# Attention scores of three heads as full-row matmuls, three projections moved to the border, one merge load moved ahead

## The chip, the cores and the metric

The kernel runs on the 8 cores of one Trainium2 chip, one launch, one batch element per core, with no traffic between cores. The time is the device time of the slowest core in microseconds (us), median of the runs.

A core has TensorE (PE: matmuls, and PEld for its weight loads), VectorE (DVE), ScalarE (ACT), GpSimd (POOL) and SyncE (SP). SP and POOL issue the DMAs. Each engine runs its own list of instructions in order and waits on semaphores for the others.

## The reference, cut to what matters

A decoder block: SwiGLU, then retention and differential attention side by side, merged by gates, then SwiGLU. The change is in the attention and at its two borders.

```python
def diff_attention(q, k, v, lam):          # q, k: (B, 8 heads, 2 maps, S, 64)
    slopes = jnp.exp2(-8.0 * (jnp.arange(H, dtype=jnp.float32) + 1.0) / H)
    ...
        bias = -slopes[:, None, None] * dist
        s = jnp.einsum('bhmqd,bhmkd->bhmqk', qb, k) * scale + bias[None, :, None]
        s = jnp.where(dist >= 0, s, -jnp.inf)
        p = jax.nn.softmax(s, axis=-1)
        a = p[:, :, 0] - lam * p[:, :, 1]
        return jnp.einsum('bhqk,bhkd->bhqd', a, v)
...
y = gates[:, :, 0] * y_ret + gates[:, :, 1] * y_diff
x = x + mod[:, 1, 2][:, None, :] * (y @ w_out[l])
```

D_MODEL is 1024, SEQ 2048; 4 retention heads in chunks of 128 tokens, 8 attention heads with two maps (m = 0, 1) of 64 dimensions each.

## The kernel before

The order of all work is written out by hand, one function per engine and stage (`pe_ret`, `dve_ret`, `pe_diff`, `act_diff`, ...).

**Retention** (to about 1014 us) runs 64 chunks q. In the last four (q = 60 to 63) PE has no retention projection left and does the 12 projections of attention head 0 in their place, three a chunk: Q, K, V of one block of 512 tokens, `pe_diff_proj(0, i)`, i = 3 block + part. DVE copies each out of PSUM (`dve_diff_evac`, semaphore d_ev), between the updates of the retention state. The retention's results go through DVE's product (L1017, semaphore r_gtd), a DMA transpose of SP (L1102) and a store to memory.

**Attention** (about 1014 to 1471 us). Each head is 40 units (query block of 512, key tile of 128), two units a step, 20 steps (p counts steps). A unit is: scores of both maps (`pe_diff_scores`, two PSUM banks), a mask on diagonal units (L1307; there the scores are 512, 384, 256, 128 columns wide), Exp on ScalarE (L1379, semaphore d_exp), P V (L1322) into accumulators, whose normaliser is a column of ones. After a query block DVE normalises (L1405, L1407, semaphore d_oall) and POOL scales (semaphore d_nrm). Scores of unit g wait for Exp of unit g - 2.

In the first three heads (N_EXT = 3) ALiBi comes from six extra rows of Q and K (`d_XQ`, `d_XK`, the rest of their 64 rows cleared by POOL), in heads 3 to 7 from the bias of Exp. The two maps stand in partitions 0 to 63 and 64 to 127 of one tile, and their matmuls of 64 rows are issued as a pair, which PE runs side by side:

```python
    for m in range(2):
        i = pe.matmul(banks[m][:, off:512], lhsT=t.d_K[k][half[m], kk], rhs=t.d_Q[k][half[m], q], start=True,
                      stop=j < 0 and h >= N_EXT)
```

The projections of the following heads are spread over a head's steps: `PIECES` is a list of pieces (one projection each, 8 row chunks), with step, place (MID or POST P V) and how many of the 8 chunks. They all write bank 7, so each waits for DVE's copy of the one before. A head has 11 pieces, the last 7. Head h has its tiles in set (h + 1) % 2.

**The merge** begins with gates (L1516, from the normalised input at hand), then retention's half 0 (`m_g0`, loaded long before) and half 1 (`m_g1`), both L1529, then the attention part (`m_din`, L1545). SP loads m_g1 and m_din (L1490, L1499) after the last head's output is transposed. POOL loads 2.5 MB of weights for the next quarter at the same time.

Of the kernel before, what the change touches and what calls it, by code (L numbers as in the profile page):

```python
# [14 lines left out]
S = 2048  # L15
# [959 lines left out]
def act_ret(act, t, s):  # L975
    for q in range(4):
        act_ret_proj(act, t, s, q)
    for q in range(64):
        n = q % 16
        if n != 15:  # L980
            u = R_UPD[q]
            act.wait_ge(s.r_kt, u + 1)
            if u >= 2:
                act.wait_ge(s.r_kv, u - 1)
            gam = 1.0 - 2.0 ** (-5 - q // 16)
            act.activation(out=t.r_k2[u % 2][:, :], in_=t.psT6[:, 0:256], func=AF.Copy,
                           scale=float(gam ** 128)).then_inc(s.r_k2, 1)
# [12 lines left out]

# [93 lines left out]
def sp_ret(sp, d, t, s):  # L1094
    for b in range(16):
        h, tb = divmod(b, 4)
        if b >= 2:
            sp.wait_ge(s.rsp[b % 2], 16 * (b // 2))
        for c in range(4):
            q = 4 * b + c  # L1100
            sp.wait_ge(s.r_gtd, q + 1)
            sp.dma_start_transpose(out=t.r_gst[b % 2][:, :, c * 128:(c + 1) * 128],  # L1102
                                   in_=t.r_gtd[q % 2][:, :]).then_inc(s.r_tg[q % 2], 16)
        for k in range(2):
            sp.wait_ge(s.r_tg[k], 16 * (2 * b + 2))
        sp.dma_start(out=d.ret_sp[tb, :, h * 4:(h + 1) * 4, :], in_=t.r_gst[b % 2][:, :, :]).then_inc(s.rsp[b % 2], 16)
        if b == 14:
            sp.wait_ge(s.d_z, 3)
            sp_diff_ali(sp, d, t, s, 0)

# [31 lines left out]
               [(9, POST, 4), (10, MID, 4)]]  # L1142


def pieces_at(p, where):

    h, step = divmod(p, NS)
    if h > 7:
        return []
    out = []  # L1150
    for n, parts in enumerate(PIECES if h < 7 else PIECES_LAST):
        lo = 0
        for at, place, count in parts:
# [22 lines left out]


def pool_diff_clear(pool, t, s, k):
    pool.memset(t.d_XQ[k][:, :], 0.0).then_inc(s.d_z, 1)
    pool.memset(t.d_XK[k][:, :], 0.0).then_inc(s.d_z, 1)  # L1180
    pool.memset(t.d_V[k][:, :, 128:129], 1.0).then_inc(s.d_z, 1)


# [42 lines left out]
def sp_diff(sp, d, t, s):  # L1226
# [20 lines left out]
def pe_diff_proj(pe, t, s, h, i, lo=0, hi=8):  # L1247
# [32 lines left out]
def pe_diff_scores(pe, t, s, g):  # L1280
# [52 lines left out]
def pe_diff(pe, t, s):  # L1333
    for p in range(8 * NS + 1):
# [62 lines left out]


# [33 lines left out]
def dve_diff(dve, t, s):  # L1432
# [47 lines left out]
def sp_merge(sp, d, t, s):  # L1480
# [366 lines left out]
def memory(nc):  # L1847
# [74 lines left out]
    t.d_Q, t.d_K, t.d_XQ, t.d_XK = [], [], [], []  # L1922
    for k, place in enumerate((f, spare)):
        t.d_Q.append(place(f"d_Q{k}", [128, S], BF16))
        t.d_K.append(place(f"d_K{k}", [128, S], BF16))
        t.d_XQ.append(place(f"d_XQ{k}", [128, S], BF16))
        t.d_XK.append(place(f"d_XK{k}", [128, S], BF16))
# [159 lines left out]
```

## Time and profile before

| | |
|---|---|
| time, median of 3 runs | 2370.6 us (2370.59 to 2370.62) |
| the profiled execution: its own time | 2371.3 us |
| its span, slowest core (core 3) | 2369.8 us |
| spans of the 8 cores | 2361.6 to 2369.8 us |
| mean granted TensorE clock of the cores | 0.974 to 0.981 |
| PE / DVE / ACT / POOL busy | 95% / 42% / 35% / 14% |
| border to attention, last retention matmul to first piece of full pace | 1013.7 to 1030.0 us |
| attention to start of merge | to 1470.9 us |

Busy times are read with care: PE counts as busy while a matmul is in its pipeline, so its rows overlap, and the distance between the starts of two rows says what one costs. A line of a timeline merges neighbouring instructions of one form (x8 is eight of them). A releaser in brackets is the work whose end let the engine go on.

### The profile page before, as it was taken

The page shows a single profiled execution, that of the slowest core. Times are in us where ns is not written, and L with a number is a line of the kernel's source. Part 1 is how long each engine was busy: PE and PEld are TensorE (multiplying, and loading weights), DVE is VectorE, ACT ScalarE, POOL GpSimd, SP SyncE. Part 2 cuts the span into 40 slices and gives each one's busy share as a digit, 9 for nine tenths or more (in the row PEclk, how much of TensorE's full clock was granted, in tenths as well). Part 3 has the DMA queues.
Part 4 walks back from the last instruction along what each step waited for, and adds up shares of the span by engine and source line. Part 5 has one row for each costly group of instructions (what it writes and reads, how often), then busy time and mean ns, then how long its engine had stood idle before and what let it go on. Part 6 is the DMA issues. An engine that isn't in the chain of part 4 may idle for free.

```text
span 2369.8 us, 38360 instructions; the slowest of 8 cores (2361.6 to 2369.8 us)
## 1 busy us (share of the span) xinstructions
PE 2250.6 (95%) x13632; PEld 1109.6 (47%) x13632; DVE 1005.2 (42%) x1714; ACT 823.6 (35%) x1183; POOL 332.3 (14%) x337
## 2 busy tenths in 40 slices
PE   4899999998999999989999999899999999999986
PEld 3444444443444444445556565344444444444433
DVE  3423142446566666643343333222237342245255
ACT  4410101135444444346567776111115301110222
POOL 1100000122011111222223323000012000000011
PEclk6899999999999999999999999999999999999988
DMA  9855543741025523212222214988750224231002
GB/s 225 117 83 78 72 67 59 107 54 18 21 46 85 85 56 52 50 56 34 33 33 33 38 29 65 232 198 210 213 143 9 40 33 71 36 54 19 1 28 115
DMA packets 183655, 177.59 MB, mean 75 GB/s; under 512 B 81512, under 2 KB 162408, under 8 KB 178864
## 3 DMA queue, kind: packets, MB, share of 16 engines
q0 software_dynamic: 111088, 85.01, 26.8%
q1 hardware_dynamic: 72384, 90.13, 12.9%
q8 instruction: 116, 1.90, 0.3%
q14 instruction: 67, 0.55, 0.1%
HBM read 226.56 MB, written 20.97 MB: 104 GB/s over the span
## 4 chain that ended last, share of the span: by engine, by line
PE 87%; DVE 5%; DMA 3%; issue 2%; POOL 1%; ACT 1%; DVEq 0%; POOLq 0%; SPq 0%; ACTq 0%
PE psum L587 13%; PE psum L559 12%; PE psum L565 12%; PE psum L894 9%; PE psum L1322 5%; PE psum L1529 5%; PE psum L891 4%; PE psum L1516 4%; PE psum L1265 4%; PE psum L1292 3%; PE psum L1269 2%; PE psum L1545 2%; PE psum L1580 2%; DMA xs<-x 2%; PE psum L430 1%
## 5 line engine op out<-in xcount | busy, mean ns | idle before, releaser
L559 PE MATMUL psum<-hT,wA 128*128 128x512 bf16 x1408 | 334.1, 380 | 6.6 <-DVE hT L253 3.3
L617 ACT ACTIVATE sa<-psum 128x512 bf16<-128x512 f32 x176 | 104.7, 596 | 671.3 <-PE psum L559 671.3
L565 PE MATMUL psum<-hT,wA 128*128 128x512 bf16 x1408 | 332.6, 379 | 0.0
L627 DVE TENSOR_TENSOR actb<-psum,sa 128x512 bf16<-128x512 f32 x176 | 121.4, 691 | 475.9 <-PE psum L565 465.6
L587 PE MATMUL psum<-actb,wB 128*128 128x512 bf16 x1408 | 321.1, 388 | 2.0 <-DVE actb L627 2.0
L636 DVE SCALAR_TENSOR_TENSOR xT<-psum,gatef,xT 128x512 f32<-128x512 f32 x256 | 191.8, 750 | 128.1 <-PE psum L587 114.2
L587 PEld LDWEIGHTS psum<-actb,wB 128*128 128x128 bf16 x1408 | 139.9, 100 | 180.7 <-issue 27.7
L1379 ACT ACTIVATE d_P<-psum,abias 128x1024 bf16<-128x1024 f32 x200 | 194.2, 986 | 73.2 <-PE psum L1307 37.2
L559 PEld LDWEIGHTS psum<-hT,wA 128*128 128x128 bf16 x1408 | 136.9, 98 | 172.0 <-issue 10.3
L565 PEld LDWEIGHTS psum<-hT,wA 128*128 128x128 bf16 x1408 | 137.8, 98 | 166.4 <-issue 0.5
L1322 PE MATMUL psum<-d_V,d_P 128*128 128x129 bf16 x2176 | 178.0, 222 | 4.3 <-DVE d_oall L1407 4.1
L1322 PEld LDWEIGHTS psum<-d_V,d_P 128*128 128x128 bf16 x2176 | 136.4, 98 | 59.5 <-issue 41.5
L1265 PE MATMUL psum<-hT,wB 128*128 128x512 bf16 x512 | 143.2, 384 | 2.7 <-DVE d_Q L1395 1.7
L1379 ACT ACTIVATE d_P<-psum 128x1024 bf16<-128x1024 f32 (+1 forms) x120 | 106.9, 896 | 73.9 <-PE psum L1296 41.2
L1040 DVE SCALAR_TENSOR_TENSOR r_R<-r_R,psum 128x512 f32<-128x512 f32 x120 | 82.0, 683 | 111.5 <-PE psum L947 111.5
L894 PE MATMUL psum<-wA,hT 128*128 128x512 bf16 x512 | 122.6, 383 | 4.2 <-ACT r_v L959 4.2
L1529 PE MATMUL psum<-m_g,wA 128*128 128x512 bf16 x512 | 114.6, 382 | 10.6 <-DMA m_g<-ret_sp 10.6
L1292 PE MATMUL psum<-d_Q,d_K 64*128 64x512 bf16 (+3 forms) x640 | 115.2, 356 | 6.8 <-ACT d_P L1379 3.7
L891 PE MATMUL psum<-hT,wA 128*128 128x512 bf16 x512 | 121.0, 379 | 0.0
L1595 ACT ACTIVATE m_s<-psum 128x512 f32<-128x512 f32 x64 | 38.1, 597 | 237.5 <-DVE m_y L1631 185.0
L1621 DVE TENSOR_TENSOR m_s<-psum,m_s 128x512 f32<-128x512 f32 x32 | 22.1, 692 | 194.7 <-PE psum L1529 194.7
L861 POOL TENSOR_TENSOR r_mv<-r_mv,nhalf 128x1 f32<-128x1 f32 x64 | 47.3, 739 | 380.7 <-DVE r_mv L1055 380.7
(151 smaller groups left out, 2664.3 us busy)
## 6 DMA issues: line engine op xcount, KB each, us to landing
m_g<-ret_sp SPq DMA_DIRECT2D x32, 1024.0 KB, 5.5
wA<-w_ffn_in POOLq DMA_DIRECT2D x20, 1024.0 KB, 15.9
wC<-w_cond POOLq DMA_DIRECT2D x14, 1024.0 KB, 9.2
wB<-w_ffn_out POOLq DMA_DIRECT2D x10, 1024.0 KB, 15.1
m_din<-diff_sp SPq DMA_DIRECT2D x12, 768.0 KB, 8.1
xs<-x SPq DMA_DIRECT2D x16, 512.0 KB, 11.5
ret_sp<-r_gst SPq DMA_DIRECT2D x16, 512.0 KB, 2.7
out<-ost SPq DMA_DIRECT2D x16, 512.0 KB, 2.7
```

The lines of the kernel that those rows point to most:

```text
L559: a = pe.matmul(pa[:, :], lhsT=wa[:, kc, ft * 128:(ft + 1) * 128], rhs=t.hT[:, kc, tsl(tb)], start=kc == 0, stop=kc == KC - 1)
L565: b = pe.matmul(pb[:, :], lhsT=wb[:, kc, ft * 128:(ft + 1) * 128], rhs=t.hT[:, kc, tsl(tb)], start=kc == 0, stop=kc == KC - 1)
L587: o = pe.matmul(po[:, :], lhsT=wo[:, ft, dc * 128:(dc + 1) * 128], rhs=t.actb[q % 2][:, ft, tsl(tb)], start=(q, ft) == terms[0], stop=(q, ...
L627: dve.tensor_tensor(out=t.actb[c % 2][:, ft, tsl(tb)], in0=t.ps[2 + n % 2][:, :], in1=t.sa[n % 2][:, :], op=ALU.mult).then_inc(s.f_act[i], 1)
L636: dve.scalar_tensor_tensor(out=t.xT[:, dc, tsl(tb)], in0=t.ps[OUT_BANK[m]][:, :], scalar=t.gatef[:, i * 8 + dc:i * 8 + dc + 1], in1=t.xT[: ...
L891: i = pe.matmul(r_bank(t, p)[:, :], lhsT=w[:, kc, cc * 128:(cc + 1) * 128], rhs=t.hT[:, kc, tsl(tb)], start=kc == 0, stop=kc == KC - 1)
L894: i = pe.matmul(r_bank(t, p)[:, :], lhsT=t.hT[:, kc, tok], rhs=(wv if part == 1 else wg)[:, kc, :], start=kc == 0, stop=kc == KC - 1)
L1265: m = pe.matmul(bank[:, :], lhsT=w[:, kc, :], rhs=t.hT[:, kc, tsl(tb)], start=kc == 0, stop=kc == KC - 1)
L1292: i = pe.matmul(banks[m][:, off:512], lhsT=t.d_K[k][half[m], kk], rhs=t.d_Q[k][half[m], q], start=True, stop=j < 0 and h >= N_EXT)
L1322: i = pe.matmul(acc(t, slot, 129), lhsT=t.d_P[g % 4][:, m, j * 128:(j + 1) * 128], rhs=t.d_V[qkv_set(h)][:, kt, 0:129], start=kt == 0 and ...
L1379: act.activation(out=t.d_P[g % 4][:, :, off:512], in_=t.psum[:, 1024 * (g % 2):1024 * (g % 2 + 1)].rearrange("p (m c) -> p m c", m=2)[:, : ...
L1529: i = pe.matmul(t.ps[4 + yc][:, :], lhsT=wro[:, half * 8 + kc, yc * 128:(yc + 1) * 128], rhs=src[:, kc, :], start=half == 0 and kc == 0, s ...
```

## The change

1. Heads 0 to 2 have a tile per map: map 0 in rows 0 to 63 of tile 0 with the six extension rows behind it (64 to 69), map 1 in rows 64 to 127 of tile 1 with its six in rows 0 to 5 and zeros up to 63. A map's scores are one matmul of 70 or 128 rows, in place of one of 64 and one of 64. Heads 3 to 7 keep the pair. DVE copies each Q and K projection of these heads in two halves.
2. The first three projections of head 1 (`EARLY`) are done in step 0, into banks 7, 4 and 5; heads 0 to 2 have ten pieces for eleven. DVE copies them after the last retention product.
3. The four extension loads of head 0 stand ahead of the transpose of chunk 59. ScalarE does a one-column Exp ahead of its last two retention instructions, so that its table is loaded there. DVE's wait for POOL's clears in step 1 is gone.
4. The first load of m_g1 stands ahead of the last transpose, and waits for the last P V alone.

```diff
+    act.activation(out=t.xvar[:, 0:1], in_=t.eps[:, 0:1], func=AF.Exp)
     act_ret_e2(act, t, s, 62)
     act_ret_e2(act, t, s, 63)
...
+            if q == 59:
+                sp.wait_ge(s.d_z, 3)
+                sp_diff_ali(sp, d, t, s, 0)
             sp.wait_ge(s.r_gtd, q + 1)
...
-        if b == 14:
-            sp.wait_ge(s.d_z, 3)
-            sp_diff_ali(sp, d, t, s, 0)
...
+EARLY = 3
+HEAD_GROUPS = [PIECES[:7] + PIECES[8:]] * 3 + [PIECES] * 4 + [PIECES_LAST]
...
+def proj_bank(t, h, i):
+
+    if h == 0:
+        return t.ps[i % 2]
+    return t.ps[(7, 4, 5)[i]] if h == 1 and i < EARLY else t.ps[7]
...
-    pool.memset(t.d_XQ[k][:, :], 0.0).then_inc(s.d_z, 1)
-    pool.memset(t.d_XK[k][:, :], 0.0).then_inc(s.d_z, 1)
+    pool.memset(t.d_Q[k][1][0:64, :], 0.0).then_inc(s.d_z, 1)
+    pool.memset(t.d_K[k][1][0:64, :], 0.0).then_inc(s.d_z, 1)
...
+            if e == 31:
+                sp.wait_ge(s.d_pv, 8 * NU)
+                sp.dma_start(out=t.m_g1[:, :, :], in_=d.ret_sp[0, :, 8:16, :]).then_inc(s.m_gi[1], 16)
             sp.wait_ge(s.d_nrm, e + 1)
...
     for m in range(2):
-        i = pe.matmul(banks[m][:, off:512], lhsT=t.d_K[k][half[m], kk], rhs=t.d_Q[k][half[m], q], start=True,
-                      stop=j < 0 and h >= N_EXT)
-    if h < N_EXT:
-        for m in range(2):
-            i = pe.matmul(banks[m][:, off:512], lhsT=t.d_XK[k][half[m], kk], rhs=t.d_XQ[k][half[m], q], start=False,
-                          stop=j < 0)
+        if h < N_EXT:
+            r, tile = (slice(0, 70), slice(0, 128))[m], m
+        else:
+            r, tile = (slice(0, 64), slice(64, 128))[m], 0
+        i = pe.matmul(t.ps[2 * (g % 2) + m][:, off:512], lhsT=k_set[tile][r, kk], rhs=q_set[tile][r, q], start=True, stop=j < 0)
...
         if p == 0:
+            pe_diff_proj(pe, t, s, 1, 0)
             pe.wait_ge(s.r_osb, 64)
         pe_diff_pieces(pe, t, s, p, MID)
         if p == 1:
-            pe.wait_ge(s.r_R, 240)
+            pe.wait_ge(s.d_ev, 12 + EARLY)
...
+        if p == 0:
+            pe_diff_proj(pe, t, s, 1, 1)
+            pe_diff_proj(pe, t, s, 1, 2)
...
-        dve.tensor_copy(out=t.d_K[k][:, tsl(tb)], in_=bank[:, :]).then_inc(s.d_ev, 1)
+        if h < N_EXT:
+            dve.tensor_copy(out=t.d_K[k][0][0:64, tsl(tb)], in_=bank[0:64, :])
+            dve.tensor_copy(out=t.d_K[k][1][64:128, tsl(tb)], in_=bank[64:128, :]).then_inc(s.d_ev, 1)
...
-        if p == 1:
-            dve.wait_ge(s.d_z, 6)
+        if p == 0:
+            dve.wait_ge(s.r_gtd, 64)
+            for i in range(EARLY):
+                dve_diff_evac(dve, t, s, 1, i)
```

PE at the border, before, from the first scores of head 0 on (wB_49 holds head 1's weights; L1292 and L1296 are scores, L1307 masks, L1265 the Q or K part of a projection, L1322 P V):

```order
L1292 MATMUL psum<-d_Q_138,d_K_139 128x512 x2
L1296 MATMUL psum<-d_XQ_140,d_XK_141 128x512 x2
L1307 MATMUL psum<-umask,idb 128x128 x2
L1292 MATMUL psum<-d_Q_138,d_K_139 128x384 x2
L1296 MATMUL psum<-d_XQ_140,d_XK_141 128x384 x2
L1307 MATMUL psum<-umask,idb 128x128 x2
L1265 MATMUL psum<-hT,wB_49 128x512 x4
L1292 MATMUL psum<-d_Q_138,d_K_139 128x256 x2
```

The same place of the change (L1314 scores, L1324 masks, L1285 and L1289 the projections):

```order
L1314 MATMUL psum<-d_Q_138,d_K_140 128x512
L1314 MATMUL psum<-d_Q_139,d_K_141 128x512
L1324 MATMUL psum<-umask,idb 128x128 x2
L1285 MATMUL psum<-hT,wB_49 128x512 x8
L1314 MATMUL psum<-d_Q_138,d_K_140 128x384
L1314 MATMUL psum<-d_Q_139,d_K_141 128x384
L1324 MATMUL psum<-umask,idb 128x128 x2
L1285 MATMUL psum<-hT,wB_49 128x512 x8
L1289 MATMUL psum<-wB_49,hT 128x128 x32
L1285 MATMUL psum<-hT,wB_49 128x512 x4
L1314 MATMUL psum<-d_Q_138,d_K_140 128x256
L1314 MATMUL psum<-d_Q_139,d_K_141 128x256
```

Three whole projections now stand between the scores of units 0, 1 and 2, and a unit's scores are two instructions for four.

DVE at the border, before, from the last retention products on:

```order
L1017 TENSOR_TENSOR r_gtd_119<-r_nbf_127,r_sg_112 128x512
L1017 TENSOR_TENSOR r_gtd_120<-r_nbf_128,r_sg_112 128x512
L1436 MEMSET psum 128x130
L1395 TENSOR_SCALAR d_Q_134<-psum 128x512
L1405 RECIPROCAL d_rr<-psum 128x9
```

The same place of the change:

```order
L1018 TENSOR_TENSOR r_gtd_119<-r_nbf_127,r_sg_112 128x512
L1018 TENSOR_TENSOR r_gtd_120<-r_nbf_128,r_sg_112 128x512
L1465 MEMSET psum 128x130
L1420 TENSOR_SCALAR d_Q_134<-psum 64x512
L1421 TENSOR_SCALAR d_Q_135<-psum 64x512
L1415 CAST d_K_136<-psum 64x512
L1416 CAST d_K_137<-psum 64x512
L1411 CAST d_V_144<-psum 128x4x128
L1420 TENSOR_SCALAR d_Q_134<-psum 64x512
L1421 TENSOR_SCALAR d_Q_135<-psum 64x512
L1434 RECIPROCAL d_rr<-psum 128x9
```

The five copies of the early projections stand behind the last retention product. Each copy of a Q or K projection is two rows; so it is in the four last retention chunks too, where each has one Q, one K and one V copy.

SP at the end of the attention, before (L1238 transposes, L1490 is m_g1, L1499 m_din, L1222 the last head's store, L1488 the next m_g0):

```order
L1238 DMA_TRANSPOSE d_dst_132<-d_n_150 128x4x128
L1238 DMA_TRANSPOSE d_dst_132<-d_n_151 128x4x128
L1490 DMA m_g_157<-ret_sp 128x4096
L1499 DMA m_din<-diff_sp 128x3072
L1222 DMA diff_sp<-d_dst_132 128x4x512
```

The same place of the change:

```order
L1256 DMA_TRANSPOSE d_dst_132<-d_n_150 128x4x128
L1252 DMA m_g_157<-ret_sp 128x4096
L1256 DMA_TRANSPOSE d_dst_132<-d_n_151 128x4x128
L1530 DMA m_din<-diff_sp 128x3072
L1237 DMA diff_sp<-d_dst_132 128x4x512
```

The load of m_g1 moved ahead of the last transpose.

## Rows read from the trace of the kernel before

**Rows 1.** Page of the profile, part 1: busy us, share of the span, instructions.

```profile
PE 2250.6 (95%) x13632; PEld 1109.6 (47%) x13632; DVE 1005.2 (42%) x1714; ACT 823.6 (35%) x1183; POOL 332.3 (14%) x337
```

**Rows 2.** Stretches: length, busy us (instructions) by engine, granted clock, DMA share, GB/s.

```profile
1018.00:1020.00 2.00, 2.00 (x8) 0.65 (x6) 1.17 (x7) 0.81 (x1) 0.75 (x1) 0.50 0.00 0
...
1160.00:1200.00 40.00, 40.00 (x426) 21.89 (x425) 12.41 (x19) 24.70 (x26) 9.98 (x10) 1.00 0.20 23
...
1360.00:1400.00 40.00, 38.92 (x419) 24.02 (x415) 16.75 (x26) 27.31 (x30) 10.07 (x10) 1.00 0.31 44
```

**Rows 3.** Timeline of PE in head 0: start, length, line, operation.

```profile
1069.01 0.63 PE L1322 MATMUL psum<-d_V,d_P 128*128 128x129 bf16 x8
1069.47 0.38 PE L1265 MATMUL psum<-hT,wB 128*128 128x512 bf16 x1
1069.79 0.39 PE L1292 MATMUL psum<-d_Q,d_K 64*128 64x512 bf16 x2
1070.01 0.38 PE L1296 MATMUL psum<-d_XQ,d_XK 64*128 64x512 bf16 x2
1070.32 0.60 PE L1265 MATMUL psum<-hT,wB 128*128 128x512 bf16 x2
...
1071.85 0.63 PE L1322 MATMUL psum<-d_V,d_P 128*128 128x129 bf16 x8
```

**Rows 4.** The same steps of head 3, whose scores are paired without extension rows.

```profile
1244.21 0.62 PE L1322 MATMUL psum<-d_V,d_P 128*128 128x129 bf16 x8
...
1246.62 0.62 PE L1322 MATMUL psum<-d_V,d_P 128*128 128x129 bf16 x8
```

**Rows 5.** First scores after the starts of heads 1, 3 and 4 (PE).

```profile
1083.04 0.39 PE L1292 MATMUL psum<-d_Q,d_K 64*128 64x512 bf16 x2
...
1202.80 0.39 PE L1292 MATMUL psum<-d_Q,d_K 64*128 64x512 bf16 x2
...
1257.28 0.39 PE L1292 MATMUL psum<-d_Q,d_K 64*128 64x512 bf16 x2
```

**Rows 6.** Waits of PE in heads 3 to 7: us in total, times, longest.

```profile
PE psum L1322 <- DVE d_oall L1407: 4.1, 6, 1.0
PE psum L1269 <- DVE d_K L1393: 1.3, 5, 0.4
```

**Rows 7.** Timeline of PE at the border; in brackets idle us before, and releaser.

```profile
1015.21 0.39 PE L1292 MATMUL psum<-d_Q,d_K 64*128 64x512 bf16 x2 [1.52 <-DMA d_XK<-c_kx]
...
1018.35 1.91 PE L1265 MATMUL psum<-hT,wB 128*128 128x512 bf16 x4
1023.45 0.29 PE L1292 MATMUL psum<-d_Q,d_K 64*128 64x256 bf16 x2 [3.18 <-ACT d_P L1379]
...
1030.01 1.02 PE L1265 MATMUL psum<-hT,wB 128*128 128x512 bf16 x4 [0.71 <-DVE d_Q L1395]
```

**Rows 8.** Timeline of DVE at the border.

```profile
1010.27 0.68 DVE L1395 TENSOR_SCALAR d_Q<-psum 128x512 bf16<-128x512 f32 x1
1010.87 0.68 DVE L1393 CAST d_K<-psum 128x512 bf16<-128x512 f32 x1
...
1022.25 0.17 DVE L1436 MEMSET psum<- 128x130 f32 x1
...
1034.10 0.69 DVE L1420 TENSOR_TENSOR d_oall<-d_o 128x512 f32<-128x512 f32 x1
1034.89 0.69 DVE L1426 TENSOR_REDUCE d_ss<-d_oall 128x4 f32<-128x512 f32 x1
```

**Rows 9.** Timeline at the start of the merge: PE, then SP's queue.

```profile
1492.00 4.95 PE L1529 MATMUL psum<-m_g,wA 128*128 128x512 bf16 x16 [10.61 <-DMA m_g<-ret_sp]
...
1480.73 0.41 SPq L1490 DMA_DIRECT2D m_g<-ret_sp  x1
```

**Rows 10.** DMA issues, size each, median us to landing: page, then 1479 to 1500.

```profile
m_g<-ret_sp SPq DMA_DIRECT2D x32, 1024.0 KB, 5.5
...
m_din<-diff_sp SPq DMA_DIRECT2D x1, 768.0 KB, 14.3
```

More of the change, by code:

```diff
@@ L1150, in pieces_at @@
     out = []
-    for n, parts in enumerate(PIECES if h < 7 else PIECES_LAST):
+    done = 12 + EARLY + sum(len(groups) for groups in HEAD_GROUPS[:h])
+    for n, parts in enumerate(HEAD_GROUPS[h]):
         lo = 0
@@ L1154, in pieces_at @@
             if (at, place) == (step, where):
-                out.append(divmod(12 + len(PIECES) * h + n, 12) + (lo, lo + count))
+                out.append(divmod(done + n, 12) + (lo, lo + count))
             lo += count
     return out
+def proj_bank(t, h, i):
+    if h == 0:
+        return t.ps[i % 2]
+    return t.ps[(7, 4, 5)[i]] if h == 1 and i < EARLY else t.ps[7]
 def epi_at(p):
@@ L1213, in sp_diff_ali @@
     k = qkv_set(h)
-    for m in range(2):
-        sp.dma_start(out=t.d_XQ[k][64 * m:64 * m + 6, :], in_=d.qx[h]).then_inc(s.d_ali[h % 2], 16)
-        sp.dma_start(out=t.d_XK[k][64 * m:64 * m + 6, :], in_=d.kx[h]).then_inc(s.d_ali[h % 2], 16)
+    sp.dma_start(out=t.d_Q[k][0][64:70, :], in_=d.qx[h]).then_inc(s.d_ali[h % 2], 16)
+    sp.dma_start(out=t.d_K[k][0][64:70, :], in_=d.kx[h]).then_inc(s.d_ali[h % 2], 16)
+    sp.dma_start(out=t.d_Q[k][1][0:6, :], in_=d.qx[h]).then_inc(s.d_ali[h % 2], 16)
+    sp.dma_start(out=t.d_K[k][1][0:6, :], in_=d.kx[h]).then_inc(s.d_ali[h % 2], 16)
 def sp_diff_spill(sp, d, t, s, h):
@@ L1257, in pe_diff_proj @@
             r_wait_proj(pe, s, 190 + i)
+    elif lo == 0 and h == 1 and 0 < i < EARLY:
+        pe.wait_ge(s.r_R, 240)
     elif lo == 0:
         pe.wait_ge(s.d_ev, 12 * h + i)
-    bank = t.ps[i % 2 if h == 0 else 7]
+    bank = proj_bank(t, h, i)
     tb, part = divmod(i, 3)
@@ L1286, in pe_diff_scores @@
         pe.wait_ge(s.d_exp, g - 1)
-    k = qkv_set(h)
-    banks = [t.ps[2 * (g % 2) + m] for m in range(2)]
-    half = [slice(0, 64), slice(64, 128)]
+    q_set, k_set = t.d_Q[qkv_set(h)], t.d_K[qkv_set(h)]
     q, kk = slice(qb * 512 + off, (qb + 1) * 512), tsl(kt, 128)
     for m in range(2):
-        i = pe.matmul(banks[m][:, off:512], lhsT=t.d_K[k][half[m], kk], rhs=t.d_Q[k][half[m], q], start=True,
-                      stop=j < 0 and h >= N_EXT)
-    if h < N_EXT:
-        for m in range(2):
-            i = pe.matmul(banks[m][:, off:512], lhsT=t.d_XK[k][half[m], kk], rhs=t.d_XQ[k][half[m], q], start=False,
-                          stop=j < 0)
+        if h < N_EXT:
[3 more added lines that the diff above has]
+        i = pe.matmul(t.ps[2 * (g % 2) + m][:, off:512], lhsT=k_set[tile][r, kk], rhs=q_set[tile][r, q], start=True, stop=j < 0)
     if j < 0:
@@ L1386, in dve_diff_evac @@
     dve.wait_ge(s.d_pj, 12 * h + i + 1)
-    bank = t.ps[i % 2 if h == 0 else 7]
+    bank = proj_bank(t, h, i)
     tb, part = divmod(i, 3)
@@ L1392, in dve_diff_evac @@
     elif part == 1:
-        dve.tensor_copy(out=t.d_K[k][:, tsl(tb)], in_=bank[:, :]).then_inc(s.d_ev, 1)
+        if h < N_EXT:
+            dve.tensor_copy(out=t.d_K[k][0][0:64, tsl(tb)], in_=bank[0:64, :])
+            dve.tensor_copy(out=t.d_K[k][1][64:128, tsl(tb)], in_=bank[64:128, :]).then_inc(s.d_ev, 1)
+        else:
+            dve.tensor_copy(out=t.d_K[k][0][:, tsl(tb)], in_=bank[:, :]).then_inc(s.d_ev, 1)
+    elif h < N_EXT:
+        dve.tensor_scalar(out=t.d_Q[k][0][0:64, tsl(tb)], in0=bank[0:64, :], scalar1=0.125, scalar2=None, op0=ALU.mult)
+        dve.tensor_scalar(out=t.d_Q[k][1][64:128, tsl(tb)], in0=bank[64:128, :], scalar1=0.125, scalar2=None,
+                          op0=ALU.mult).then_inc(s.d_ev, 1)
     else:
-        dve.tensor_scalar(out=t.d_Q[k][:, tsl(tb)], in0=bank[:, :], scalar1=0.125, scalar2=None,
+        dve.tensor_scalar(out=t.d_Q[k][0][:, tsl(tb)], in0=bank[:, :], scalar1=0.125, scalar2=None,
                           op0=ALU.mult).then_inc(s.d_ev, 1)
@@ L1489, in sp_merge @@
             sp.wait_ge(s.m_pr, 2 * k)
-        sp.dma_start(out=t.m_g1[:, :, :], in_=d.ret_sp[tb, :, 8:16, :]).then_inc(s.m_gi[1], 16)
+            sp.dma_start(out=t.m_g1[:, :, :], in_=d.ret_sp[tb, :, 8:16, :]).then_inc(s.m_gi[1], 16)
         if k:
@@ L1921, in memory @@
     spare = Arena(nc, t.wA1, t.wA1 + 16384)
-    t.d_Q, t.d_K, t.d_XQ, t.d_XK = [], [], [], []
+    t.d_Q, t.d_K = [], []
     for k, place in enumerate((f, spare)):
[L1924 to L1927, printed above, removed]
+        t.d_Q.append([place(f"d_Q{k}{m}", [128, S], BF16) for m in range(2)])
+        t.d_K.append([place(f"d_K{k}{m}", [128, S], BF16) for m in range(2)])
     last_P = f("d_P3", [128, 2, 512], BF16)
```

## The prediction

> **What bounds the kernel now.** I read the page's busy times first: TensorE (PE) is busy 95% of the span [rows 1]. Then the table of stretches. In heads 0 to 2 of the attention PE is busy 40.0 of 40 us, with ScalarE at 24.7; in heads 3 and later it idles about 1.1 of 40 [rows 2]. So early heads are PE's own work, and a us taken from PE there is a us of the end, until another engine is as slow. The head starts say the same: heads 1 and 2 take (1202.80 - 1083.04)/2 = 59.9 us each, head 3 takes 54.5 [rows 5], though it has as many projections, masks and P V. Two stretches are not PE's: the border from retention to attention, where PE waits four times for others [rows 7], and the start of the merge, where it waits 10.6 us for a load [rows 9].
>
> **Part 1: scores as full rows.** The timeline of one step in head 0 [rows 3] has one unit's scores as two paired instructions of 64 rows (L1292) and two of the extension (L1296). Two paired ones advance 0.22 us, what one full 512-column matmul takes (L1265 x2 lasts 0.22 longer than x1). But going in costs extra: from the single L1265 at 1069.47 to the pair is 0.32, not 0.22. Going out too: from 1070.01 to 1070.32 is 0.31. A unit thus costs 0.32 + 0.22 + 0.31 less the 0.22 of the L1265 = 0.63 to 0.64. After, two full matmuls: 2 x 0.216 = 0.43. Saved: 0.21 us a unit, the narrow diagonal units too, since the extra belongs to the change between paired and full. Check: the two units of rows 3 take 2.84 (1069.01 to 1071.85); less 2 x 0.21 that is 2.42, and head 3 does the same step with one pair a unit in 2.41 [rows 4], where the pair's two halves save what its entry and exit cost.
> Whether 70 rows (64 + 6) count as full is shown by no row. Bounds: nothing saved (a change at 70 rows costs what it costs at 64), or all 0.21. I take all, as the instruction goes beyond 64 rows.
> The Trainium skill (TensorEngine Tiling (Array Packing), Available Configurations) lists row tiles of 128, 64 and 32 alone, which puts 70 rows in the 128 mode, and under Key Properties it has a change of mode drain the engine. The gaps at 1069.79 and 1070.32 agree. Its Theoretical Speedup, up to 2x for 64 rows, would argue against full rows: by it a pair costs 0.22 and the two pairs 0.43, so the change would gain nothing; the row has 0.64.
> 40 units a head give 8.5 us; head 0's first six are in the border sum, so 34 x 0.21 = 7.2 there.
>
> **Part 2: three projections leave heads 0 to 2.** A projection is 8 x 0.216 = 1.73 us; each of these heads has one fewer: 5.2 in all.
>
> **Part 3: what PE waits for once it is quicker.** A step then has head 3's pace, so head 3's waits appear: 1.5 us a head from the 1.1 in 40 [rows 2], mostly P V waiting for the normaliser's read of the accumulators (L1407, 6 waits, 4.1 us) and a projection for the copy of the one before it in the single bank 7 [rows 6]. 1.3 + 1.5 + 1.5 = 4.3.
> The copies of Q and K are now two, of 64 partitions, each with the same 512 columns, so as long as one of 128: 0.68. The second adds 0.60 if the two overlap as d_Q and d_K do (1010.27, 1010.87), or 0.79 if it starts like a dependent one (1034.10, 1034.89) [rows 8]. I take 0.70.
> The Trainium skill (VectorE: DVE Perf Modes, Two Vector instructions with no wait between them) says that an instruction whose operands start in another quadrant of partitions is held until all earlier ones have finished; halves at partitions 0 and 64 are such a case, and so is what follows. By it the second half adds near 0.79 or more, and the sum below is some 2 us larger. No row of this kernel shows it.
> In a head, PE has two P V groups and one unit's scores (0.46 + 0.43 + 0.46 = 1.35) between a piece's last matmul and the next piece. One copy with a hand-over at either side (0.15 each, a little above the 0.10 of rows 8) is 1.0; two are 1.7. So PE waits 0.35 for each split copy. Head 0 makes six (head 1's parts 4, 6, 7, 9, 10 and head 2's first Q), head 1 seven, head 2 none: 2.1 + 2.4 = 4.5.
> Heads: head 0 -7.2 - 1.7 + 1.3 + 2.1 = -5.5; head 1 -8.5 - 1.7 + 1.5 + 2.4 = -6.3; head 2 -8.5 - 1.7 + 1.5 = -8.7. Sum **-20.5**.
>
> **Part 4: the border.** In the last four retention chunks DVE is the chain: PE's V projection waits for the copy of Q, then DVE waits for that projection. The Q copy's second half lies on it four times: 4 x 0.7 = 2.8. K's second half lies beside the 32 matmuls and costs nothing. DVE's last retention product, just ahead of the memset at 1022.25, ends near 1025.05; with the memset 1025.25. Then come five copies of head 1's early parts, which wait in DVE's order behind that product though PE has computed them: 5 x 0.7 = 3.5, to 1028.75. PE has by then done its three projections (wide gaps in rows 7 hold their 5.2 us) and stands at the fourth one's wait for the third copy. It goes on at 1028.9. To the piece that started at 1030.01 before, it has: two half pieces 1.73, P V 20 x 0.057 = 1.14, scores of four units 0.22 + 0.11 + 0.43 + 0.43, masks 0.22: 4.3, so 1033.2. The clock is at half in 1018 to 1020 after short gaps [rows 2], where four matmuls take 1.91 instead of 1.02 [rows 7]; after a gap of some 4.5 us I add 1.0. Border **+4.2**, ends +2 and +6.
> Moves that cost nothing: the four extension loads ahead of chunk 59's transpose remove the 1.52 wait at 1015.21, but DVE's chain sets the time now. Of the SP queue only that transpose stands behind them, and its input comes later than they are issued. The early table load of ScalarE makes Exp ready sooner (PE waited 3.18 at 1023.45), but PE now stands at the copies. What is late next is DVE. If the copies were free, the Exp wait would come back first. The clears of 64 rows are as long as before and DVE no longer waits for them (0.71 at 1030.01).
>
> **Part 5: merge load.** m_g1 was issued at 1480.73, behind the last head's normalised output, and PE waited from 1481.4 to 1492.0 [rows 9]. Now it is issued at the last P V, 48 matmuls of 0.216 ahead of 1481.4, so near 1471.0, into a free queue, and is there after 5.5 us [rows 10]. PE runs on through 16 x 0.216 to 1484.8 and then needs m_din, whose issue still waits for the last head's normalised output and stands behind its transpose, near 1480.7. It took 14.3 us with 1024 KB ahead of it [rows 10]. That queue carried 1024 KB in 11.1 us beside the weight loads of POOL; at this rate 768 KB take 8.3, so it lands at 1489.0. Bounds: 1486.2 (5.5 us), 1495.5 (as before). PE then needs 3.45 plus 1.35 of half clock, as in the 4.95 at 1492.00: 1493.8, against 1496.8 + 3.45 = 1500.2 before. **-6.4**, ends -0.5 and -10.
>
> **Sum.** -20.5 + 4.2 - 6.4 = -22.7. The profiled execution took 2371.3 (span 2369.8 and 1.5 around it), so 2348.6; the median shown is 0.7 lower, 2370.6: **2348**. A difference under 0.2% (4.7 us) can't be told from none here.
>
> **Rivals.**
> - *The waits of part 3 don't arise* (DVE has time enough): -8.8 more, less 1 for other small waits: 2340. For it: DVE is busy a third of the time. Against: rows 6.
> - *The merge gains nothing*: m_din stays bound by POOL's loads and lands at 1495.5: 2353 to 2354. For it: 2.5 MB of weights share the engines. Against: it was behind 1024 KB of its own queue.
> - *Full rows don't remove the gaps*: 70 rows change the mode as 64 do. Then heads give -5.2 and the split copies, now hidden in a slower PE, about +2: 2371 - 3 + 4 - 6 = 2366, no measurable change.
> - *Slower*: the 70-row matmul costs a drain in and out (0.20) and its weights load in the open (0.10). 117 units x 0.30 = 35 against the 22.7: 2383. It decides from 0.20 us a unit on. Against: full matmuls between others show no gap at all in rows 3.
>
> **Chances.** Forecast 0.62 (own range 2342 to 2354), waits absent 0.12, merge nothing 0.13, gaps stay 0.08, slower 0.05. The range 2337 to 2358 holds the first three but for their edges. Faster 0.88, same 0.07, slower 0.05.
>
> **What would show it.** Right: heads 1 and 2 at 52 us each; P V to scores without a gap, a unit's scores at 0.43; L1407 and copies among PE's releasers in heads 0 to 2; five copies in a row on DVE after the memset, with PE idle some 4 us; the merge wait moved from m_g to m_din, near 4 us. Wrong: gaps of 0.10 around the 70-row matmuls, an Exp wait in the heads, m_din landing 14 us after issue, or the retention cycle unchanged at the split copies.

## The result and the profile after

The changed kernel takes 2364.4 us (median of 10 runs), before 2370.6: ratio 0.9973, 95% interval 0.9964 to 0.9982. By the medians it is 6.2 us faster (6.4 by the ratio) where 22.7 were forecast, outside the range of 2337 to 2358. Some executions of every kernel run slower on one half of the chip; all ratios here leave them out. Its profiled execution took 2364.7 with a span of 2363.2 on core 0.

The page, part 1, of the kernel after (columns as in [rows 1]):

```profile
PE 2212.5 (94%) x13165; PEld 1121.2 (47%) x13392; DVE 1022.3 (43%) x1738; ACT 823.6 (35%) x1184; POOL 332.9 (14%) x337
```

PE lost 38 us of busy time and the span only 6.6. Busy time counts a matmul as long as it is in the pipeline, so the end cannot be read from it. The table of stretches on core 0 (columns as in [rows 2]) shows where PE stands still:

```profile
1060.00:1080.00 20.00, 15.32 (x172) 11.17 (x172) 7.33 (x11) 12.59 (x14) 5.99 (x6) 0.96 0.19 21
1080.00:1120.00 40.00, 27.56 (x272) 19.29 (x278) 15.38 (x23) 16.47 (x21) 6.66 (x6) 0.85 0.30 40
1120.00:1160.00 40.00, 38.52 (x418) 27.79 (x422) 18.67 (x29) 29.32 (x33) 10.40 (x11) 1.00 0.26 27
1160.00:1200.00 40.00, 38.82 (x419) 27.94 (x426) 15.46 (x25) 27.55 (x31) 14.85 (x14) 1.00 0.25 31
```

From 1120 on PE is at the pace of the later heads in [rows 2]. In 1080 to 1120 it has 272 instructions where 418 are normal, and the granted clock falls to 0.85. The waits of PE from 1030 to 1560 on core 0 (us in total, times, longest) give the reason in their first row:

```profile
PE psum L1285 <- DMA wB<-w_in: 12.4, 1, 12.4
PE psum L1576 <- DMA m_din<-diff_sp: 7.2, 1, 7.2
PE psum L1285 <- DVE d_V L1411: 7.0, 6, 4.9
PE psum L1339 <- DVE d_oall L1436: 6.3, 8, 1.9
```

A load of projection weights is the longest wait, and before the change PE had no such wait. PE's timeline (start, length, line, operation; in brackets idle us before, and releaser), a unit of scores with its P V, then the stop:

```profile
1070.06 0.60 PE L1314 MATMUL psum<-d_Q,d_K 70*128 70x512 bf16 x2
1070.50 0.61 PE L1339 MATMUL psum<-d_V,d_P 128*128 128x129 bf16 x8
...
1088.21 0.58 PE L1285 MATMUL psum<-hT,wB 128*128 128x512 bf16 x1 [12.42 <-DMA wB<-w_in]
1088.59 1.06 PE L1314 MATMUL psum<-d_Q,d_K 70*128 70x512 bf16 x2
```

A unit's scores advance 0.44 (1070.06 to 1070.50) with no gap on either side: part 1's saving is real. Then PE stands until 1088.21, before head 2's first Q projection. Behind it a pair lasts 1.06 for 0.60: the granted clock is 0.50 from 1088 to 1092, the lower level of 1.2 GHz. POOL's timeline around the issue of those weights, and its row among the DMA issues (KB each, median us from issue to landing; three issues of one head):

```profile
1073.55 1.27 POOL L1214 TENSOR_TENSOR d_n<-d_o,sublnB 128x512 bf16<-128x512 f32 x1 [0.20 <-POOL d_o L1208]
1074.76 2.73 POOL L1188 DMA_DIRECT2D wB<-w_in  x3
```

```profile
wB<-w_in POOLq DMA_DIRECT2D x3, 256.0 KB, 9.8
```

POOL issues head 2's weights after it has normalised query block 2 of head 0 (`if qb == 2`), at 1074.76. Before the change it did so at 1072.3 (core 3), and nobody needed them until step 2 of head 1, at 1089.9. Now heads 0 to 2 have ten pieces and head 1's first three projections lie at the border, so head 2's first projection stands in step 16 of head 0. PE reaches it at 1075.8, one us after the issue begins.

To compare kernels I use one event in each head: the start of the normaliser's first read of a group (`d_oall<-psum`). "Chunk" is from one V copy to the next in the last retention chunks, "border" from the last V copy to the first read, head 0 from there to the fourth read, and so on. "Head 0" thus leaves out what stands ahead of its first read. All on core 0, in us:

| kernel | chunk | border | head 0 | head 1 | head 2 | head 3 |
|---|---|---|---|---|---|---|
| before | 7.70 | 16.9 | 55.2 | 59.9 | 59.4 | 54.5 |
| after | 8.41 | 19.7 | 62.1 | 54.8 | 51.4 | 54.1 |

Heads 1 and 2 gave 5.1 and 8.0, head 0 lost 6.9. The border cost 2.8 (2.5 between the medians of the cores) and the four chunks another 2.8. The stop differs by core: 7.8 to 12.4 us, and head 0 takes 58.1 to 62.1.

The border on DVE:

```profile
1008.51 0.69 DVE L1411 CAST d_V<-psum 128x512 bf16<-128x512 f32 x1 [0.78 <-PE psum L1289]
...
1013.34 0.67 DVE L1420 TENSOR_SCALAR d_Q<-psum 64x512 bf16<-64x512 f32 x1
1014.02 0.69 DVE L1421 TENSOR_SCALAR d_Q<-psum 64x512 bf16<-64x512 f32 x1
1014.75 0.68 DVE L1415 CAST d_K<-psum 64x512 bf16<-64x512 f32 x1
1015.45 0.69 DVE L1416 CAST d_K<-psum 64x512 bf16<-64x512 f32 x1
1016.92 0.69 DVE L1411 CAST d_V<-psum 128x512 bf16<-128x512 f32 x1 [0.78 <-PE psum L1289]
...
1025.64 0.17 DVE L1465 MEMSET psum<- 128x130 f32 x1
1025.79 0.68 DVE L1420 TENSOR_SCALAR d_Q<-psum 64x512 bf16<-64x512 f32 x1
...
1028.64 0.69 DVE L1411 CAST d_V<-psum 128x512 bf16<-128x512 f32 x1
```

The V copies stand 8.41 apart, 0.71 more than before. The second Q half starts 0.68 after the first, where whole copies in [rows 8] are 0.60 apart. After the memset stand five copies, to 1029.3 (forecast 1028.75). PE at the same place, and at the start of the merge:

```profile
1022.98 1.95 PE L1289 MATMUL psum<-wB,hT 128*128 128x128 bf16 x32
...
1029.86 1.49 PE L1285 MATMUL psum<-hT,wB 128*128 128x512 bf16 x3 [4.92 <-DVE d_V L1411]
...
1476.68 7.07 PE L1560 MATMUL psum<-m_g,wA 128*128 128x512 bf16 x31
1491.00 2.72 PE L1576 MATMUL psum<-m_din,wA 128*128 128x512 bf16 x6 [7.25 <-DMA m_din<-diff_sp]
```

The wait for the copies is 4.92, the 10.61 for m_g of [rows 9] is gone, and 7.25 for m_din stand in its place (core 0 itself had waited 11.1 for m_g). SP's queue there:

```profile
1469.90 0.34 SPq L1252 DMA_DIRECT2D m_g<-ret_sp  x1
1478.63 1.19 SPq L1256 DMA_TRANSPOSE d_dst<-d_n  x1
1480.08 0.36 SPq L1530 DMA_DIRECT2D m_din<-diff_sp  x1
```

From the last normaliser read to the first matmul of the second merge step it is now 23.4 to 27.9 us over the cores, before 27.6 to 30.4.

### The profile page after: what moved, and what is told of

It reads as the page before. It is cut to its first block, busy times and chain, and to the rows that moved or that the text cites. A ratio compares the mean times of both kernels' runs of the same rounds, so it can differ in the third digit from the quotient of the medians.

```text
span 2363.2 us, 37679 instructions; the slowest of 8 cores (2352.5 to 2363.2 us)
## 1 busy us (share of the span) xinstructions
PE 2212.5 (94%) x13165; PEld 1121.2 (47%) x13392; DVE 1022.3 (43%) x1738; ACT 823.6 (35%) x1184; POOL 332.9 (14%) x337
## 4 chain that ended last, share of the span: by engine, by line
PE 83%; DVE 6%; DMA 4%; issue 3%; POOL 2%; ACT 1%; DVEq 0%; POOLq 0%; SPq 0%; ACTq 0%
PE psum L587 13%; PE psum L559 12%; PE psum L565 12%; PE psum L894 9%; PE psum L1560 4%; PE psum L1547 4%; PE psum L891 4%; PE psum L1339 4%; PE psum L1285 3%; PE psum L1314 3%; PE psum L1576 2%; PE psum L1289 2%; DMA xs<-x 2%; PE psum L1611 2%; PE psum L430 1%
## 5 line engine op out<-in xcount | busy, mean ns | idle before, releaser
L1285 PE MATMUL psum<-hT,wB 128*128 128x512 bf16 x472 | 132.9, 385 | 24.3 <-DMA wB<-w_in 12.4
L1314 PE MATMUL psum<-d_Q,d_K 64*128 64x512 bf16 (+10 forms) x623 | 133.0, 353 | 3.2 <-ACT d_P L1400 0.5
```

What stands on the lines that cost most here:

```text
L1285: m = pe.matmul(bank[:, :], lhsT=w[:, kc, :], rhs=t.hT[:, kc, tsl(tb)], start=kc == 0, stop=kc == KC - 1)
L1314: i = pe.matmul(t.ps[2 * (g % 2) + m][:, off:512], lhsT=k_set[tile][r, kk], rhs=q_set[tile][r, q], start=True, stop=j < 0)
```

## The experiments

Kernels are compared by their ratios to the kernel before, which took 2372 to 2374 us in these runs; differences in us are ratios times 2370.6, and one between two kernels carries both intervals.

Theory A: the loss is the weight load's place; the rest of the forecast holds. Rival B: the stop hides other costs of the change (split copies, border), and without it little comes back.

**1. The load earlier** (of the kernel after). POOL issues head 2's weights after query block 0 of head 0.

```diff
-            if qb == 2 and h + 2 < 8:
+            if qb == (2 if h else 0) and h + 2 < 8:
```

> The changed kernel with one edit: POOL issues the weight load of head 2 after query block 0 of head 0 instead of after block 2. Theory A (the change brought head 2's first projection forward to step 16 of head 0, right behind that load's issue, and PE's 12.4 us wait for wB plus the half clock behind it is what the forecast lacked): 13 to 16 us less than the change, 2348 to 2352, and no wait for wB in the trace. Theory B (DVE's copies and accumulator reads limit heads 0 to 2, the wait for the load only stood in front of other waits): at most 4 us less, 2360 or more, with the idle time of heads 0 to 2 now released by DVE.

Ratio to before 0.9925 [0.9902, 0.9947], or 2352.8: 11.4 us less than the kernel after by the ratios. Head 0 lost 14.5 on core 0, whose stop had been the longest. POOL's issue, the stretch that had been empty, and PE's waits from 1030 to 1190:

```profile
1045.98 2.72 POOL L1188 DMA_DIRECT2D wB<-w_in  x3
```

```profile
1080.00:1120.00 40.00, 35.94 (x393) 25.67 (x391) 21.60 (x34) 23.70 (x29) 9.95 (x9) 1.00 0.14 27
```

```profile
PE psum L1339 <- DVE d_oall L1436: 2.5, 2, 1.9
PE psum L1285 <- DVE d_Q L1421: 2.5, 4, 1.0
PE psum L1289 <- DVE d_K L1416: 1.8, 4, 0.9
```

The weight wait is gone and the clock back at 1.00 (2.4 GHz). The copies' waits stay where they were (in the kernel after 2.6, 2.8 and 1.8). Theory A holds, as B's 2360 lies outside the interval of 2347 to 2358; the gain of 11.4 falls short of the 13 to 16 that A said.

**2. Parts alone.** Three kernels. Merge load alone is the kernel before with this (and without the same load at its old place in the first merge step):

```diff
             e = 4 * h + qb
+            if e == 31:
+                sp.wait_ge(s.d_pv, 8 * NU)
+                sp.dma_start(out=t.m_g1[:, :, :], in_=d.ret_sp[0, :, 8:16, :]).then_inc(s.m_gi[1], 16)
             sp.wait_ge(s.d_nrm, e + 1)
```

> The kernel before with the merge load alone moved ahead of the last transpose. Theory A (the load's wait is replaced by one for m_din, which lands some 10 us after its issue): 3 to 5 us less than before, 2366 to 2367.5, with a wait of 6 to 7 us at the first m_din matmul. Theory B (m_din lands 8 us after its issue, as forecast): 6.4 less, 2364. Theory C (POOL's weight loads share the engines and nothing is gained): 2370 to 2371.

Without the border's projections is the kernel after with this (and without the three projections in step 0):

```diff
-EARLY = 3
-HEAD_GROUPS = [PIECES[:7] + PIECES[8:]] * 3 + [PIECES] * 4 + [PIECES_LAST]
+EARLY = 0
+HEAD_GROUPS = [PIECES] * 7 + [PIECES_LAST]
```

> The changed kernel without the move to the border (EARLY = 0, heads 0 to 2 with eleven pieces, the third projection's banks and waits as before); full rows, early extension and table loads and the merge load stay. Theory A (the late weight load comes from the move alone): no wait for wB, the three projections (5.2 us) are back in the heads, the border is some 5 us shorter, so 2349 to 2353, about what the early load gives. Theory B (DVE limits): 2360 or more.

Full rows and split copies only is that kernel, less the merge load, the extension loads and the one-column Exp at their new places.

> The kernel before with full rows for heads 0 to 2 and the split copies they need, nothing else of the change. If a unit's scores cost 0.21 us less (120 units, 25 us), head 3's waits appear (4.3), the split copies cost 0.35 each in the heads (4.5) and 0.7 to 0.8 four times at the end of retention (3): 13 us less than before, 2357. If the gaps at the change of row mode stay with 70 rows: 3 to 7 us more than before, 2374 to 2378. If the waits for the copies are hidden: 2352.

| kernel | ratio [95%] | chunk | border | head 0 | head 1 | head 2 |
|---|---|---|---|---|---|---|
| load earlier | 0.9925 [0.9902, 0.9947] | 8.40 | 19.1 | 47.6 | 54.7 | 51.5 |
| merge load alone | 0.9987 [0.9976, 0.9997] | | | | | |
| no border projections | 0.9955 [0.9927, 0.9983] | 8.40 | 16.2 | 50.6 | 56.4 | 54.3 |
| full rows only | 0.9957 [0.9943, 0.9970] | 8.41 | 15.9 | 51.2 | 56.4 | 54.3 |

The merge load alone gives 3.1 us (0.7 to 5.7 by its interval), half of the forecast's 6.4. The longest wait on its slowest core, where the cores have 5.4 to 8.5:

```profile
PE psum L1548 <- DMA m_din<-diff_sp: 8.4, 1, 8.4
```

The kernel without the border's projections has no wait for weights, but it missed its expectation of 2349 to 2353: its ratio makes 2359.9, with an interval of 2353 to 2367. Against it the load earlier has 7.5 us less in heads 0 to 2 (161.3 to 153.8) and 2.9 more at the border of core 0 (3.8 between the medians of the cores), so the border projections are worth some 4 to 5; the two ratios are 7 us apart, with intervals that overlap. Taken out of the kernel after, they take the stop with them, which is why that kernel came out no slower than the change (the intervals overlap). Full rows alone: heads 161.9 for 174.5, less 12.6, chunks +2.8, border -1.0; that is -10.8, and measured -10.2. Between the last two rows stand the extension loads, the early table load and the merge load; their ratios cannot be told apart.

**3. What the second copies cost.** Two kernels from the two sides. One copy (the load earlier, and rows 0 to 63 of Q and K not copied; map 0's scores read tile 1, so the attention of heads 0 to 2 is not computed, though the matmuls are the same):

```diff
-            dve.tensor_copy(out=t.d_K[k][0][0:64, tsl(tb)], in_=bank[0:64, :])
...
-            r, tile = (slice(0, 70), slice(0, 128))[m], m
+            r, tile = (slice(0, 70), slice(0, 128))[m], 1
```

> The kernel with head 2's weights loaded early (2353), with one copy of 64 partitions for each Q and K projection of heads 0 to 2 in place of two: the copy of map 0's Q and K is left out, and map 0's scores read map 1's tile, so the attention of these heads is not computed, while the matmuls are the same. It prices the split. Forecast's sizes: 2.8 at the end of retention, 1.4 at the border, 4.5 in the heads, 8 to 9 in all, 2344. If DVE is what limits heads 0 to 2 more widely (L1436 makes PE wait 6.9 us there): 12 or more, 2340 or less, with heads 1 and 2 at 50 us each. If the split is mostly hidden: under 4.

Ratio 0.9878 [0.9862, 0.9893]: 11.1 us less than the load earlier. Chunk 7.83, heads 0 to 2 45.5, 51.7 and 51.4, so 2.1 and 3.0 less in the two heads that copy, and 2.3 in the chunks. The border's median over the cores goes from 19.7 to 16.6, 3.0 less, so that 10.4 of the 11.1 are found. PE's waits in 1030 to 1190 (slowest core):

```profile
PE psum L1339 <- DVE d_oall L1434: 2.4, 3, 0.9
PE psum L1285 <- DVE d_Q L1419: 0.8, 2, 0.7
```

The border is not the same on all cores: 19.2 on cores 0 and 6, 18.1 on core 3, 16.3 to 16.8 on the other five. PE at the end of its wait for the copies, on core 0 and then on core 2:

```profile
1027.10 1.49 PE L1285 MATMUL psum<-hT,wB 128*128 128x512 bf16 x3 [3.48 <-DVE d_V L1411]
1029.02 1.91 PE L1285 MATMUL psum<-hT,wB 128*128 128x512 bf16 x4
```

```profile
1028.36 1.02 PE L1285 MATMUL psum<-hT,wB 128*128 128x512 bf16 x4 [3.08 <-DVE d_V L1411]
```

On core 0 four matmuls behind the wait take 1.91 us (granted clock 0.50 in 1028 to 1032), on core 2 1.02 (clock 1.00). The three cores with the long border are the three whose clock falls to 0.50 behind this wait. So a part of what the copies cost at the border is the clock and not the wait.

This kernel also shows what makes the second half start late. Its Q copy and its K copy both have 64 partitions, and both lie in rows 64 to 127 (DVE, core 0):

```profile
1012.36 0.69 DVE L1419 TENSOR_SCALAR d_Q<-psum 64x512 bf16<-64x512 f32 x1
1012.97 0.69 DVE L1415 CAST d_K<-psum 64x512 bf16<-64x512 f32 x1
```

They start 0.61 apart, as two whole copies do. In the kernel after, the second Q half (rows 64 to 127, at 1014.02) starts 0.68 behind the first, and the first K half (rows 0 to 63 again, and from another bank, at 1014.75) 0.73 behind that. So what takes the overlap away is the change of rows, not the size of 64 partitions and not the shared bank.

Split only (the kernel before, each Q and K copy of heads 0 to 2 in halves into the old tile; the K copy is shown):

```diff
-        dve.tensor_copy(out=t.d_K[k][:, tsl(tb)], in_=bank[:, :]).then_inc(s.d_ev, 1)
+            dve.tensor_copy(out=t.d_K[k][0:64, tsl(tb)], in_=bank[0:64, :])
+            dve.tensor_copy(out=t.d_K[k][64:128, tsl(tb)], in_=bank[64:128, :]).then_inc(s.d_ev, 1)
```

> The kernel before, paired scores and all, with only its Q and K copies of heads 0 to 2 made in two halves. Forecast's sizes: 0.7 four times in the last retention chunks, 2.8 to 3.2 us, and in the heads less than the 4.5 of the quick kernel, since PE has 0.4 us more a step: 3 to 5 more than before, 2374 to 2376. If the heads are unaffected: 2373.5. If the halves overlap (0.60 for the second, as for two whole copies): chunks of 8.3 us; if the second is held until the first ends (0.69 and more): 8.4 us or longer.

Ratio 1.0035 [1.0022, 1.0048], 8.3 us slower: 5.7 in heads 0 to 2 (57.7, 62.1, 60.4), 2.8 in the chunks, 0.4 at the border. That is more than the 3 to 5 expected. The copies are not hidden by a slower PE, as I had it in a rival:

```profile
PE psum L1265 <- DVE d_Q L1400: 3.2, 4, 1.4
PE psum L1269 <- DVE d_K L1395: 0.9, 2, 0.7
PE psum L1322 <- DVE d_oall L1415: 0.9, 2, 0.7
```

**4. The merge, one transfer further.** The load earlier, with the first m_din load ahead of the last transpose too (its data was written by earlier heads):

```diff
+                sp.wait_ge(s.dsp[0], 16 * 3)
+                sp.wait_ge(s.dsp[1], 16 * 3)
+                sp.dma_start(out=t.m_din[:, 0:6, :], in_=d.diff_sp[0, :, 0:6, :]).then_inc(s.m_di, 16)
             sp.wait_ge(s.d_nrm, e + 1)
```

> The kernel with head 2's weights loaded early (2353), and with the first m_din load also ahead of the last transpose, behind m_g1. Theory A (the merge's gain was lost to m_din's landing 10 to 11 us after an issue that stands at the last transpose, among POOL's loads): the 7 us wait and the half clock behind it go, 8 us less, 2344 to 2346, from the last P V to the end of the first merge step 17.5 us instead of 25.4. Theory B (a wait for the next load, m_g0 of the second step or the transposed tile d_dst, takes its place): 3 or less.

Ratio 0.9922 [0.9898, 0.9946], no gain. From the last normaliser read to the second merge step it is now 16.8 us on every core, without a wait, but that step waits for its m_g, 3.7 to 6.5 us over the cores (core 4):

```profile
PE psum L1563 <- DMA m_g<-ret_sp: 6.5, 1, 6.5
```

```profile
1464.87 1.19 SPq L1259 DMA_TRANSPOSE d_dst<-d_n  x1
1472.81 0.37 SPq L1237 DMA_DIRECT2D diff_sp<-d_dst  x1
1473.28 0.53 SPq L1522 DMA_DIRECT2D m_g<-ret_sp  x1
```

The store of the last head can't go before its transpose has landed, 7.9 us after issue, and m_g stands behind the store. Beside it run POOL's loads of the second set of merge weights. Hold: POOL waits with those until the first merge step is done.

```diff
     if qd == 1:
         pool.wait_ge(s.d_pv, 7 * NU)
+        pool.wait_ge(s.m_pd, 2)
```

> As load_din (early weight load, m_g1 and m_din ahead of the last transpose; 2351 to 2353), with POOL's 2.5 MB of weights for the second quarter issued after the first merge step. Theory A (the merge's start is bound by the shared DMA engines: POOL's loads slow the transpose to 8 us and with it the m_g0 behind it, so PE's wait just moved from m_g1 to m_din to m_g0): that 6.5 us wait goes or falls under 2, 5 to 8 us less, 2344 to 2348. Theory B (SP's own queue is the bound, whoever else loads): no change. Theory C (the weights then land too late for step 4, 54 us later): a new wait for wA or wB, no gain.

Ratio 0.9874 [0.9858, 0.9891]: 11 us less than with m_din early alone by the ratios, 7 by the times (2344.2 and 2351.3). The two intervals do not overlap. By the ratios the gain is more than the 5 to 8 expected, by the times it is within them. Core 1, and the row of the transposes:

```profile
1465.95 1.18 SPq L1259 DMA_TRANSPOSE d_dst<-d_n  x1
1468.49 0.37 SPq L1237 DMA_DIRECT2D diff_sp<-d_dst  x1
1468.96 0.45 SPq L1523 DMA_DIRECT2D m_g<-ret_sp  x1
```

```profile
d_dst<-d_n SPq DMA_TRANSPOSE x2, 2.5
```

The same transpose now lands in 2.5 us, and on no core has PE a DMA wait left from the attention to the second merge step.

**5. The copies in the last retention chunks to ScalarE**, on top of m_din early. DVE keeps the V copies alone.

```diff
+        if q >= 60:
+            act_diff_evac0(act, t, s, q - 60)
         if q >= 2:
             act_ret_e2(act, t, s, q - 2)
```

> As load_din, with the Q and K copies of head 0 in the last four retention chunks done by ScalarE (four instructions a chunk, idle there) and only V left to DVE. If DVE's chain sets these chunks at 8.4 us each, as the changed kernel's trace shows (7.7 before), each becomes at least 1.4 and up to 2.5 shorter: 6 to 9 us less than load_din, 2336 to 2340. If another chain of the chunk (state update, then P V, ScalarE's results) is as long: under 2.

The chunk is 7.22 (8.41 in the kernel that it builds on, and 7.70 in the kernel before), 1.2 less where at least 1.4 were expected. There is no ratio for it; the lowest time is 2345.5, 3.5 under that of the kernel that it builds on, and not the 6 to 9 expected.

**6. One early projection for three**, on top of m_din early (`EARLY = 1`, and ten pieces in head 0 alone).

> As load_din, with one early projection at the border instead of three. If the border's extra (6.3 us from the changed kernel's first normaliser read, of which about 3 are the five copies and the half clock after PE's 4.9 us wait) comes from the copies that hold P V: the border is 3 us shorter, and the heads get 3.5 to 5 us longer: 0 to 2 us more than load_din. If a projection in the heads costs more than its 1.73 us (copies in DVE's way): 3 or more us above load_din.

Ratio 0.9930 [0.9915, 0.9946]; the intervals overlap, but in the same runs the medians are 2355.6 us against 2351.3. Border 16.9 (19.6 with three; medians of the cores 17.0 and 19.9), heads 47.6, 56.4 and 54.3, which is 4.5 more. By the stages three projections are better than one by some 2 us, once the weights are there.

**7. Together**: 5 and hold.

> The candidate for the best version: early weight load, early m_din, the Q and K copies of head 0 on ScalarE, and POOL's weights for the merge's second quarter issued only after the first merge step. It should add up: early load 2353, ScalarE's copies 5 to 6 less (its trace so far shows 7.2 us a chunk for 8.4 and the first normaliser read 6 us earlier), held weights 4 to 7 less if they are what the second step's m_g0 waits for: 2340 to 2344. If the held weights come too late for the second quarter, 2348 or more with a wait for wA.

Ratio 0.9853 [0.9838, 0.9868], 35 us under the kernel before and 28 under the change; at 2339.6 us the fastest of all. Its interval overlaps with that of hold, whose median in the same runs is 2344.2. PE's waits from 975 to 1560, the last retention chunks included, have no DMA among them (core 3, three of its rows):

```profile
PE psum L1359 <- DVE d_oall L1457: 6.3, 8, 1.5
PE psum L1305 <- DVE d_V L1432: 6.1, 6, 5.0
PE psum L1309 <- ACT d_Q L979: 1.7, 3, 0.6
```

## Why the prediction was wrong

**Part 1, full rows: right for a unit.** A unit's scores advance 0.44 for the 0.43 forecast, and 70 rows run between full matmuls without a gap. The two rivals with a change of mode at 70 rows (2366 and 2383) are refuted by the timeline.

**Part 2, three projections leave the heads: the step that failed.** The work did leave. But taking pieces out of head 0 moves head 2's first projection from step 2 of head 1 to step 16 of head 0. The step as I wrote it counted PE's matmuls only and never asked when their weights are issued. They are issued by POOL after query block 2 of head 0; PE arrives one us later and waits 7.8 to 12.4 us, and what follows runs at 1.2 GHz at first. With the load alone moved, 11.4 us come back. The term itself was too small: in head 2, which copies nothing in halves, a projection fewer saved 2.8 us (54.3 with eleven pieces, 51.5 with ten), not 1.7, for PE's waits in that head also fall, from 2.2 to 1.3.

**Part 3, new waits: right in kind; that the sum is so close is luck.** With the weights in time the three heads take 153.8 for 174.5, less 20.7 (forecast 20.5). But two terms miss in opposite directions. In head 2 full rows with their new waits gave 5.1 (59.4 to 54.3) where 8.5 - 1.5 = 7.0 were forecast, and the projection gave the 2.8 for 1.7. PE's waits there, 2.2 for 1.5, are a part of the first miss; the rest of it is not found. Two further errors are small. The second half of a copy starts 0.69 after the first, as long as a whole copy, and the next instruction 0.70 to 0.73 after that; 0.70 was forecast. The Trainium skill (VectorE: DVE Perf Modes, Two Vector instructions with no wait between them) says that an instruction that starts in another quadrant of partitions than the one before it is held until the earlier have finished. The trace agrees: 0.68 for 0.60, and 0.61 where both copies start in row 64; the 0.79 that I had worked out as its dearer end was not reached. Hiding in a slower PE, which the rival assumed, does not happen: split alone costs 8.3, not 4.8.

**Part 4, the border: right in its mechanism.** Five copies in a row, then PE's wait of 4.92 (forecast some 4.5). Four chunks cost 0.71 each, 2.8, and the border some 2.5 more (between the medians of the cores; 2.8 on core 0): 5.3 for 4.2. What the early extension loads and the early table load bring is under what the runs can tell.

**Part 5, the merge: mis-sized.** 6.4 forecast, 3.1 measured alone. m_g went, and PE then waited 5.2 to 8.4 us for m_din, where I had some 4. I had scaled the 11.1 us of m_g to its size, 8.3; on core 0 it landed 10.7 us after its issue. The runs point to the weight loads of POOL beside it: in experiment 4, with m_din early, the next m_g is late, and when POOL holds back, all are on time. No run held POOL back with m_din at its place in the change, so for m_din itself this is argued and not shown.

Sum by measured terms: -20.7 + 5.3 - 3.1 = -18.5; the load earlier has -17.8 (ratio 0.9925). From that to the change's -6.4 is the weight wait with what follows it, 11.4. So without the weight wait the forecast of -22.7 would have been some 4 to 5 us too good, most of it in part 5 (3.3) and part 4 (1.1).

## What to carry to other kernels

When a step moves earlier, follow every load that it consumes: who issues it, behind which wait, when it lands, and when it is now needed. A queue of pieces moves all that stands behind the removed piece, another head's work too. And at a place where transfers share the engines, taking away one wait hands it to the next transfer (m_g, then m_din, then the next m_g), until the traffic that competes is held back.

## What the runs showed of the hardware

- Two copies of 64 partitions with the same 512 columns, the first from partition 0 and the second from partition 64, cost twice one of 128 and do not overlap: starts 0.68 to 0.69 apart, where whole ones are 0.60 apart and two that both start at partition 64 are 0.61 apart.
- The attention's last DMA transpose landed in 2.4 to 2.5 us with POOL's weight loads held back, and in 5.7 to 8.8 us beside them.
- A stop of 12.4 us brought the clock to 1.2 GHz for what followed (1.06 for a pair that takes 0.60), which the sum by waits alone leaves out. With one copy, the same wait at the border left the clock at 2.4 GHz on the five cores where it was 3.08 to 3.12 us, and was followed by 1.2 GHz on the three where it was 3.15 to 3.48 us; their border was at least 1.3 us longer.
